# First gate weight chunk issued beside the first x tile, its products placed between the transposes, and the step orders remade

**Profiler page.** One profiled execution on the slowest core, in us unless ns is written; L12 is line 12 of the kernel. 1 busy time (PEld: TensorE's weight loads), 2 busy tenths in 40 slices (PEclk: granted clock), 3 DMA queues, 4 the chain that ended last, 5 costly groups with the idle time before them and its releaser, 6 DMA issues.

```text
span 315.6 us, 6189 instructions; the slowest of 8 cores (313.0 to 315.6 us)
## 1 busy us (share of the span) xinstructions
PE 297.2 (94%) x1877; PEld 147.9 (47%) x1911; DVE 218.6 (69%) x313; ACT 201.5 (64%) x431; POOL 82.7 (26%) x128
## 2 busy tenths in 40 slices
PE   7779989999999999999999999999899999999991
PEld 2444434445445445556444444554444444444551
DVE  5726634589456766889577379899766847857885
ACT  3627817586448587857877583776555867667665
POOL 1995011224300000252200024486420001333000
PEclk9999999999999999999999999999999999999998
DMA  7999999999940387348102519678583431050025
GB/s 181 192 161 162 155 161 220 239 198 194 202 88 3 115 244 176 135 102 142 60 19 81 186 32 231 158 138 222 150 205 129 117 86 66 0 201 0 2 86 199
DMA packets 33776, 42.93 MB, mean 136 GB/s; under 512 B 14472, under 2 KB 23440, under 8 KB 33488
## 3 DMA queue, kind: packets, MB, share of 16 engines
q1 hardware_dynamic: 28128, 30.42, 36.9%
q0 software_dynamic: 5328, 11.77, 22.5%
q10 hardware_dynamic: 288, 0.35, 0.3%
HBM read 38.10 MB, written 10.95 MB: 155 GB/s over the span
## 4 chain that ended last, share of the span: by engine, by line
PE 55%; DMA 26%; POOL 6%; DVE 4%; issue 4%; ACT 3%; ACTq 0%; DVEq 0%; SPq 0%; POOLq 0%
PE ps L303 31%; PE ps L413 15%; DMA w_in_bf<-w_in_l 14%; DMA X<-x_all 6%; DMA y<-X 4%; POOL w_in_bf L2133 4%; PE ps L338 3%; DMA hT<-xs 2%; PE ps L435 1%; DVE xs L1521 1%; ACT junk L849 1%; DVE X L1758 1%; DVE X L1667 1%; DVE qp L1572 1%; PE ps L403 1%
## 5 line engine op out<-in xcount | busy, mean ns | idle before, releaser
L303 PE MATMUL ps<-hT,w_in_bf 128*128 128x512 bf16 x726 | 168.7, 379 | 5.2 <-DMA w_in_bf<-w_in_l 2.8
L303 PEld LDWEIGHTS ps<-hT,w_in_bf 128*128 128x128 bf16 x752 | 71.6, 98 | 86.9 <-issue 5.8
L849 ACT ACTIVATE junk<-X 128x1024 bf16<-128x1024 f32 x30 | 31.6, 1053 | 15.9 <-DVE X L1660 8.7
L2175 POOL COPY carry<-hp 128x2 f32<-128x2 f32 x16 | 4.2, 270 | 123.7 <-DVE hp L1623 123.2
L1636 DVE SCALAR_TENSOR_TENSOR fb<-hp,idp_sb,fb 128x512 f32<-128x512 f32 x32 | 31.3, 979 | 5.3 <-ACT fb L1001 4.2
L935 ACT ACTIVATE fs<-ps 128x512 f32<-128x512 f32 x32 | 19.0, 592 | 23.1 <-PE ps L303 14.6
L338 PE MATMUL ps<-w_v_bf,hT 128*128 128x512 bf16 x125 | 29.9, 379 | 1.7 <-ACT vt L948 0.8
L413 PE MATMUL ps<-w_out_bf,mixG 128*128 128x512 bf16 x118 | 30.7, 379 | 0.3 <-issue 0.2
L413 PE MATMUL ps<-w_out_bf,mixC 128*128 128x512 bf16 x119 | 30.6, 379 | 0.0
L1660 DVE TENSOR_TENSOR X<-ps,X 128x512 f32<-128x512 f32 x30 | 20.4, 686 | 14.2 <-PE ps L413 12.1
L2180 POOL TENSOR_TENSOR fb<-fb,fs 128x512 f32<-128x512 f32 x16 | 21.6, 1351 | 28.6 <-DVE fb L1636 15.1
(11 more groups left out here) (176 smaller groups left out, 415.2 us busy)
## 6 DMA issues: line engine op xcount, KB each, us to landing
X<-x_all SPq DMA_DIRECT2D x25, 512.0 KB, 5.4
y<-X SPq DMA_DIRECT2D x15, 512.0 KB, 2.8
w_in_bf<-w_in_l POOLq DMA_DIRECT2D x24, 256.0 KB, 23.2
w_out_bf<-w_out_l POOLq DMA_DIRECT2D x2, 1024.0 KB, 55.9
X<-gla_in SPq DMA_DIRECT2D x8, 256.0 KB, 6.1
gla_s<-X SPq DMA_DIRECT2D x8, 256.0 KB, 5.6
w_v_bf<-w_v_l POOLq DMA_DIRECT2D x4, 256.0 KB, 22.7
X<-x_all POOLq DMA_DIRECT2D x2, 512.0 KB, 36.9
```

The lines of the kernel that those rows point to most:

```text
L303: ins = e.matmul(out=b[:], lhsT=w_in[:, c, kc, :], rhs=HT[i % 2][:, kc, :], start=(kc == 0), stop=(kc == KC - 1))
L849: e.activation(out=junk[:], in_=src[:], func=AF.Square, accum_out=st[:, n, 0:1]).then_inc(act_norm.sem, act_norm.step("sum", *name))
```

**Old kernel.**

- median of 3 runs: 316.71 us (316.25 to 316.78)
- the profiled execution's own time: 317.19 us
- its span, slowest core: 315.6 us (cores 313.0 to 315.6)
- TensorE busy: 297.2 us, 94%
- VectorE / ScalarE / GpSimd busy: 218.6 / 201.5 / 82.7 us
- granted TensorE clock, mean of the core: 0.997
- chain that ended last: PE 55%, DMA 26%, POOL 6%, DVE 4%, issue 4%, ACT 3%

**Computes.**

```python
def mixer_layer(x, S0, conv0, norm_gain, w_in, w_gk_up, b_gk, gla_norm_gain, conv_w, w_out):
    h = rmsnorm(x, norm_gain)                        # x: (B, L, 1024)
    proj = jnp.einsum('bld,dn->bln', h, w_in)        # 3600 columns
    q, k, v, g_gla, gk_lr, u, b_gate, c_gate, g_conv = jnp.split(proj, SPLIT_IDX, axis=-1)
    gk = log_sigmoid(gk_lr @ w_gk_up + b_gk) / 16.0
    o, S_new = gla_chunked(q, k, v, gk, S0)          # S_t = diag(a_t) S_{t-1} + k_t^T v_t ; o_t = q_t S_t
    o = rmsnorm(o, gla_norm_gain) * silu(g_gla)      # 4 heads, dk 64, dv 128
    hc = c_gate * u
    hp = concat([conv0, hc], axis=1)
    yc = b_gate * sum(conv_w[j] * hp[:, j:j + L] for j in range(3)) * silu(g_conv)
    return x + concat([o, yc]) @ w_out, S_new, hp[:, -2:]
# y = rmsnorm(mixer_layer(...)), for the prompt (zero states) and for the decode tokens (given states)
```

**Patch.** The wait for x tile 0 moves from chunk 0 to chunk 1 in GpSimd's queue. The products of gate chunk 0 with x tile 0 are made after the second burst, and those with tile 1 after the third; those of chunk 1 with tiles 0 and 1 now stand ahead of the transpose of tile 3. Behind that, the lists of TensorE, ScalarE, VectorE, GpSimd and SyncE are remade over all four blocks; the order in which GpSimd's queue loads the weights stays.

```diff
             def w_load(c):
-                if c == C_G:
+                if c == C_G + 1:
                     q.wait_ge(x_in[0], "x", 0, 0)
...
             burst(18, "burst0", at=0)
             x_transpose(0, 0, at=1)
             burst(6, "burst1", at=2)
-            x_transpose(0, 1, at=3)
-            burst(5, "burst2", at=4)
-            x_transpose(0, 2, at=5)
-            gate_tile(0, 0, at=6)
+            gate_tile(0, 0, at=3)
+            x_transpose(0, 1, at=4)
+            burst(5, "burst2", at=5)
             gate_tile(0, 1)
-            x_transpose(0, 3, at=7)
-            gate_tile(1, 0, at=0)
+            x_transpose(0, 2, at=6)
+            gate_tile(1, 0, at=7)
             gate_tile(1, 1)
+            x_transpose(0, 3, at=0)
             gate_tile(0, 2)
             gate_tile(1, 2)
-            key(0, 0, at=2)
+            low(0, at=2)
+            key(0, 1, at=1)
+            gate_logits(0, 1, at=5)
+            query(0, 0, at=4)
             gate_tile(0, 3)
-            low(0, at=1)
-            query(0, 0, at=4)
-            gate_logits(0, 0, at=3)
-            key(0, 1, at=5)
-            gate_logits(0, 1, at=7)
-            query(0, 1, at=1)
-            gate_tile(1, 3)
-            d_conv_in(at=3)
-            gate(0, 2, at=6)
+            query(0, 1, at=6)
+            gate(0, 2, at=0)
+            gate_logits(0, 0, at=2)
+            conv(0, 0, 0, at=5)
...
             x_load(0, 0)
+            x_load(0, 1)
             d_conv_load()
-            x_load(0, 1)
             x_load(0, 2)
             x_load(0, 3)
```

More of the change, by code:

```diff
@@ L618, in tensor_program @@
-            gla(0, 2, at=4)
-            x_transpose(1, 0, at=7)
+            query(0, 1, at=6)
+            gate(0, 2, at=0)
+            gate_logits(0, 0, at=2)
+            conv(0, 0, 0, at=5)
+            conv(0, 0, 1, at=1)
+            conv(0, 0, 2, at=3)
+            conv(0, 0, 3, at=2)
+            key(0, 0, at=6)
+            val(0, 3, 0, 2, at=0)
+            val(0, 0, 0, 2, at=4)
+            val(0, 3, 2, 4)
+            gate(0, 3, at=6)
+            val(0, 2, 0, 2, at=5)
+            val(0, 2, 2, 4)
@@ new lines, in tensor_program @@
+            val(0, 1, 0, 2, at=5)
+            conv(0, 1, 0, at=0)
+            gla(0, 0, at=7)
+            update(0, 1, at=4)
+            val(0, 1, 2, 4)
+            val(0, 1, 4, 6)
+            conv(0, 2, 2, at=0)
+            norm_sum(0, 0, at=3)
+            val(0, 1, 6, 8)
+            score(0, 1, at=1)
+            conv(0, 2, 0, at=6)
+            conv(0, 2, 3, at=2)
+            conv(0, 1, 3, at=1)
+            score(0, 3, at=3)
+            x_transpose(1, 0, at=6)
+            conv(0, 2, 1, at=7)
@@ new lines, in tensor_program @@
+            conv(0, 3, 0, at=1)
+            update(0, 0, at=5)
+            val(1, 0, at=6)
+            x_transpose(1, 2, at=7)
+            x_transpose(1, 1, at=0)
+            conv(0, 3, 2, at=1)
+            val(1, 2, at=6)
+            gla(0, 1, at=7)
+            val(1, 1, at=5)
+            gla(0, 2, at=0)
+            norm_sum(0, 1, at=2)
+            x_transpose(1, 3, at=3)
+            conv(0, 3, 3, at=1)
+            norm_sum(0, 2, at=4)
+            conv(1, 3, 2, at=5)
+            low(1, at=6)
@@ new lines, in tensor_program @@
+            conv(0, 3, 1, at=2)
+            gla(0, 3, at=3)
+            key(1, 0, at=4)
+            norm_sum(0, 3, at=7)
+            gate_logits(1, 1, at=6)
+            query(1, 1, at=0)
+            query(1, 0, at=2)
+            key(1, 1, at=7)
+            out(0, 2, 1, at=6)
+            out(0, 1, 1, at=1)
+            gate(1, 0, at=3)
+            out(0, 0, 0, at=7)
+            gate(1, 2, at=6)
+            out(0, 0, 1, at=0)
+            gate(1, 1, at=1)
+            out(0, 3, 0, at=7)
@@ new lines, in tensor_program @@
+            conv(1, 0, 2, at=3)
+            gate_logits(1, 0, at=0)
+            out(0, 1, 0, at=6)
+            out(0, 2, 0, at=7)
+            conv(1, 0, 0, at=0)
+            d_gate(at=1)
+            d_conv("u", at=6)
+            out(0, 3, 1, at=7)
+            conv(1, 0, 1, at=3)
+            conv(1, 2, 0, at=4)
+            score(1, 0, at=0)
+            gate(1, 3, at=7)
+            score(1, 1, at=2)
+            d_conv("c", at=3)
+            conv(1, 2, 2, at=6)
+            d_conv("z", at=1)
@@ new lines, in tensor_program @@
+            conv(1, 1, 1, at=2)
+            conv(1, 2, 1, at=3)
+            conv(1, 1, 3, at=4)
+            d_val(at=7)
+            conv(1, 1, 0, at=3)
+            val(2, 0, at=1)
+            d_low(at=7)
+            gla(1, 0, at=0)
+            update(1, 0, at=5)
+            conv(1, 0, 3, at=3)
+            norm_sum(1, 0, at=6)
+            conv(1, 2, 3, at=2)
+            val(2, 1, at=7)
+            gla(1, 1, at=1)
+            conv(1, 1, 2, at=5)
+            conv(1, 3, 1, at=3)
+            d_gate_logits(at=6)
@@ new lines, in tensor_program @@
+            val(1, 3, at=7)
+            conv(2, 2, 0, at=0)
+            score(1, 2, at=6)
+            conv(1, 3, 0, at=7)
+            gla(1, 2, at=5)
+            d_key(at=2)
+            d_conv("b", at=6)
+            norm_sum(1, 1, at=4)
+            update(1, 1, at=7)
+            gate(2, 2, at=3)
+            low(2, at=2)
+            score(1, 3, at=6)
+            conv(1, 3, 3, at=4)
+            gate_logits(2, 0, at=7)
+            gla(1, 3, at=2)
+            gate(2, 1, at=6)
+            out(1, 1, 0, at=1)
@@ new lines, in tensor_program @@
+            norm_sum(1, 2, at=7)
+            out(1, 1, 1, at=4)
+            conv(2, 0, 0, at=1)
+            norm_sum(1, 3, at=7)
+            val(2, 2, at=4)
+            out(1, 0, 0, at=7)
+            out(1, 2, 1, at=5)
+            out(1, 2, 0, at=4)
+            out(1, 3, 1, at=3)
+            d_query(at=2)
+            gate_logits(2, 1, at=7)
+            conv(2, 1, 0, at=6)
+            gate(2, 0, at=5)
+            key(2, 0, at=4)
+            query(2, 1, at=3)
+            d_key_transpose(at=2)
@@ new lines, in tensor_program @@
+            conv(2, 0, 1, at=7)
+            out(1, 0, 1, at=4)
+            out(1, 3, 0, at=1)
+            d_update(0, 0, at=2)
+            conv(2, 0, 2, at=3)
+            key(2, 1, at=5)
+            conv(2, 1, 2, at=7)
+            query(2, 0, at=4)
+            d_update(0, 1, at=0)
+            d_conv_out(at=1)
+            conv(2, 0, 3, at=5)
+            score(2, 0, at=6)
+            score(2, 1, at=4)
+            d_update(1, 1, at=1)
+            d_update(1, 0, at=0)
+            conv(2, 2, 1, at=2)
@@ new lines, in tensor_program @@
+            conv(2, 1, 1, at=6)
+            d_read(0, at=3)
+            conv(2, 3, 0, at=4)
+            update(2, 0, at=7)
+            d_score(at=6)
+            conv(2, 2, 2, at=2)
+            gate(2, 3, at=5)
+            conv(2, 3, 1, at=4)
+            d_read(1)
+            conv(2, 3, 2, at=0)
+            conv(2, 1, 3, at=1)
+            d_update(2, 0, at=6)
+            val(2, 3, at=7)
+            d_update(2, 1, at=4)
+            val(3, 0, at=5)
+            gla(2, 1, at=1)
+            conv(2, 2, 3, at=7)
@@ L768, in tensor_program @@
-            norm_sum(2, 3, at=7)
+            gla(2, 0, at=4)
+            out(2, 1, 0, at=1)
             d_read(3)
-            gla(2, 2, at=1)
             d_gla()
-            out(2, 1, 0, at=4)
+            low(3, at=2)
+            query(3, 0, at=6)
             d_norm_sum(at=5)
[L774 to L778, removed]
-            query(3, 1, at=3)
-            conv(3, 0, 0, at=7)
-            key(3, 0, at=4)
@@ L782, in tensor_program @@
[L782 to L801, removed]
+            gate_logits(3, 1, at=0)
+            conv(3, 1, 0, at=7)
+            score(2, 3, at=2)
+            key(3, 1, at=5)
+            norm_sum(2, 0, at=0)
+            gate_logits(3, 0, at=3)
+            d_out(at=2)
+            key(3, 0, at=0)
+            score(2, 2, at=3)
+            conv(3, 0, 0, at=1)
+            gla(2, 3, at=5)
+            gla(2, 2, at=3)
@@ new lines, in tensor_program @@
+            conv(3, 0, 1, at=7)
+            norm_sum(2, 3, at=0)
+            gate(3, 1, at=2)
+            conv(3, 2, 2, at=4)
+            norm_sum(2, 2, at=6)
+            conv(3, 0, 2, at=1)
+            gate(3, 0, at=0)
+            conv(3, 0, 3, at=7)
+            update(3, 0, at=6)
+            out(2, 0, 1, at=5)
+            query(3, 1, at=3)
+            out(2, 3, 0, at=2)
+            conv(3, 1, 1, at=0)
+            score(3, 2, at=6)
+            conv(3, 2, 0, at=1)
+            gate(3, 3, at=5)
@@ L802, in tensor_program @@
+            out(2, 1, 1, at=3)
             score(3, 1, at=2)
-            score(3, 0, at=1)
-            out(2, 0, 1, at=0)
-            conv(3, 0, 2, at=3)
+            out(2, 0, 0, at=0)
+            out(2, 2, 0, at=1)
+            score(3, 0, at=3)
+            out(2, 3, 1, at=2)
             conv(3, 2, 1, at=5)
[L807 to L812, removed]
@@ L829, in tensor_program @@
-            out(3, 2, 1, at=2)
```

(351 more changed lines are left out.)

818 lines of the change are left out of this document (231 added, 587 removed).

**After the run.** Change in run time: +0.48%.

The changed kernel took 318.31 us (317.45 to 319.0, 8 runs) beside 316.69 us (316.25 to 317.78, 8 runs) of the kernel before: ratio 1.0048, 95% interval 1.003 to 1.0067. It is slower by 0.48%. The profiled execution took 317.88 us, with core spans of 314.2 to 316.3 us; before they were 313.0 to 315.6.

The account below looks back on a forecast made before the run. It took TensorE, busy 94% of the span, as the bound, shared with the weight stream where the change acts. Terms -1.0 + 0.9 - 0.4 = -0.5 us gave 316.2 us, range 313.8 to 318.8 us.

Parts of the forecast that it names:

- nothing that these rows let me count: Remade order of the other 250 us, beyond the first steps: worth nothing countable from the profile rows, only spread.
- At most 1.0 us taken out: Kernel start: two groups of eight gate products, about 0.5 us each, run while TensorE waits for x; -1.0 us.
- the first x tile lands 1 to 1.5 us later: Kernel start: the early gate chunk changes places with x tiles, delaying x tile 0 and the second chunk's order.
- Most of this is hidden: Vector copies ending near 17.5 us end about 1.3 us later, mostly hidden because the first key chunk came at 19.24 us.
- About 0.9 us of idle time comes back: New order leaves the landed key chunk and asks for the next, landing by about 21 us; +0.9 us of idle time.
- 0.4 us to be recovered later: The postponed key chunk's product fills a later gap, recovering about 0.4 us of the returned idle time.

**Why the prediction was wrong.**

It forecast 316.2 us, faster by 0.5 us; the kernel got slower by 1.6 us (ratio 1.0048, interval 1.003 to 1.0067; 1.0067, interval 1.0054 to 1.0081, on a second chip). The time lay in the stated range, the direction did not.

**The main cause is the remade order of steps behind the head**, that is behind the first transposes and gate products. With the wait on chunk 0 and the head put back as they were, and only the remaining orders new (x tile 1 loaded ahead of the convolution state among them), the kernel already took 316.84 us beside 314.71, ratio 1.0064 (1.004 to 1.0087), as much as the changed kernel's 1.0067. On top of the early chunk, under the old head, the same orders added 1.0 us (317.35 beside 316.33). The prediction gave this order "nothing that these rows let me count" outside its first steps. That was the failed step: the diff had rewritten all five engines' lists, and the order alone cost 2.1 us. In the trace with the order alone, TensorE waited 2.56 us for weights that had not landed between 16 and 34 us, in the mean of the cores, against 1.22 us before (on another chip of the same speed), and it lost 0.5 us more from 70 to 300 us (0.88 against 0.42), in a wait of 0.5 us for masked scores and one of 0.3 us for decode keys that the old order did not have.

The order is enough for the slowdown, but it is not the only part that costs: the early chunk alone gave 1.0044. In the changed kernel itself most of the extra lost time sits in the first 20 us (1.6 us), where the head and the early chunk act, and 0.7 us from 70 to 300 us; from 20 to 34 us it lost no more than the kernel before. A kernel with the new head and the early chunk and the old order behind them was not run, so what these two would cost together without the remade order is not known.

**"At most 1.0 us taken out" of idle time was the second failed step.** The prediction had the first gate products run while TensorE waits for x. It moved the chunk's issue from 6.6 us to about 1 us (measured 1.6) and took the landing to move with it, though it said right behind that the DMA engines are full and that the chunk only changes places with x tiles. The landing moved by 2 us in the median of the cores (first product at 13.3 instead of 15.3 us), and on the core whose rows it had read by nothing (14.14 instead of 14.30 us). TensorE stood waiting for it, there 2.77 us, with the transposes behind. Instead of 1.0 us less, the changed kernel lost 1.6 us more than the one before in the first 20 us (6.77 against 5.20, on one chip).

**That the first x tile lands 1 to 1.5 us later named the wrong tile.** Tile 0 was not late: its square began at 6.4 us in the median of the cores, against 6.7 before. What was issued behind the chunk was: the squares of tiles 2 and 3 began 4 us later on that core. With the early chunk alone added to the kernel before, where the load of x tile 1 is also behind it, tile 1 came at 12.75 us, TensorE waited 4.02 us, its clock fell to 1.2 GHz, and the kernel took 316.33 us beside 314.71, ratio 1.0044 (1.0025 to 1.0063). The changed kernel loads tile 1 ahead of the convolution state, and there tile 1 was on time.

**"Most of this is hidden" was half right.** The prediction gave late x nothing in its sum. The costs overlap. The early chunk alone costs 0.44%, the remade order alone 0.64%, both with the new head 0.67%, not 1.1%. Late x takes the place of waits for weights: the changed kernel lost 0.72 us from 20 to 34 us, where the remade order without the early chunk lost 1.45. With the remade order, the early chunk under the old head gave 1.0086 (1.0065 to 1.0108), the new head with a late chunk 1.01 (1.0077 to 1.0122), both together 1.0067 (1.0054 to 1.0081). As a pair they bring nothing over having neither (1.0064).

**"About 0.9 us of idle time comes back" for the key chunk that had landed and was left for later** had about the right size (0.7 us, 20 to 34 us, without the early chunk; in the changed kernel nothing), but its cause was not shown. With that chunk's product moved up, the waits for weight chunks from 16 to 34 us fell from 2.56 to 0.21 us, and others came: 1.3 to 1.5 us on every core, on six of them for a PSUM bank and so made by that edit's exchange of two banks, and on six cores 0.15 to 0.94 us for value weights. The ratio was 1.0056 (1.004 to 1.0072), not told apart from 1.0064. The 0.4 us to be recovered later has about the right size too: from 34 to 70 us the changed kernel lost 0.5 us less than before, and the order alone 0.3 us less. But the early chunk alone, with the old order, lost 0.6 us less there as well, so it need not be that product that fills the gap.

**Open.** In the two profiles from one chip the changed kernel's mean core span is 2.2 us longer, of which lost time up to 300 us, also as a mean over the cores, shows 1.8; with both head parts put back, on the other chip of that speed, it is 1.8 and 1.6. The tail behind the last product is the same 6.5 us. The remaining 0.2 to 0.4 us no view here places; records of products missing from the traces of some cores make sums this small uncertain. How the remade order's cost divides between block 0 and the later blocks was not settled either: two kernels with one half each got waits of 2.7 to 4.2 us at the joint.

**What to carry to other kernels.**

With the DMA engines already full, an earlier issue came back only in part as an earlier landing (about 2 us of 5), and what was issued behind it paid; expect the same until a trace shows otherwise. An in-order engine should not have a product in front of other work unless its operand's landing is known from a trace, not from its issue. And where a change rewrites whole step lists, price the lists as a change of their own: keep the headline edit and the order apart in two kernels before crediting either.

**What the runs showed of the hardware.**

- A weight chunk (256 KB as stored) issued at 1.6 us, beside four x tiles of 512 KB, was first used at 13.3 us in the median of the cores; held back until x tile 0 had landed (6.6 us on the core that was read), it was first used at 15.3 us. Five us of head start became two.
- The fall of the granted clock to its lower level, 1.2 GHz, is not the same from core to core. In the changed kernel's profile, core 0 fell after a wait of 2.04 us (0.57 from 12 to 16 us) and core 6 did not after one of 2.77 us. At the lower level five burst products took 2.34 us instead of 1.24 (core 5 of that profile, and core 1 with the early chunk alone). The Trainium skill, "TensorE: Matmul & The Clock Gate", section "What's actually happening", says that how many products of the same kernel run cold varies from run to run; the two profiles of the changed kernel agree. In the first, four cores fell and core 5 was at 0.50 from 12 to 16 us, while in the one on the second chip all eight were at 1.00 from 8 to 20 us.
- The kernel before took 316.7 us on one chip and 314.7 to 314.9 on others, 0.6% apart, with the granted clock near 1.0 on both; times of two chips can't be set beside each other for an effect of this size.
